# GpSimd's wide elementwise operations issued in three or four pieces, in a streaming encoder layer on eight cores

## The edit

Four helpers of GpSimd issue their operation in pieces; the signal that was on the one instruction is on the last piece. A build of 1152 columns becomes three of 384; a square of `ta` becomes four, one for each 128 features; the subtraction, the gain and the output gain on `vc` become four each, of 4 groups. Values, order and waits are as before.

```diff
             def build_wp(g0, g1):
                 for g in range(g0, g1):
-                    e.tensor_tensor(out=Wp[:, g * NTAB:(g + 1) * NTAB, :].rearrange("p m (s c) -> p (m s) c", s=4),
-                                    in0=wtab[:, 36 * g:36 * g + 36].unsqueeze(2).broadcast_to([128, 36, 32]),
-                                    in1=eye32.unsqueeze(1).broadcast_to([128, 36, 32]), op=ALU.mult).then_inc(g_wp, 1)
+                    for m in range(0, NTAB, 3):
+                        ins = e.tensor_tensor(out=Wp[:, g * NTAB + m:g * NTAB + m + 3, :].rearrange("p m (s c) -> p (m s) c", s=4),
+                                              in0=wtab[:, 36 * g + 4 * m:36 * g + 4 * m + 12].unsqueeze(2).broadcast_to([128, 12, 32]),
+                                              in1=eye32.unsqueeze(1).broadcast_to([128, 12, 32]), op=ALU.mult)
+                    ins.then_inc(g_wp, 1)
...
-                e.tensor_tensor(out=mb[:, :, :n], in0=ta[:, :, :n], in1=ta[:, :, :n], op=ALU.mult).then_inc(g_a2, 1)
+                for j in range(4):
+                    ins = e.tensor_tensor(out=mb[:, j, :n], in0=ta[:, j, :n], in1=ta[:, j, :n], op=ALU.mult)
+                ins.then_inc(g_a2, 1)
...
-                e.tensor_tensor(out=vc[:, :, :n], in0=vc[:, :, :n], in1=over_k(mean_t, n, 16), op=ALU.subtract).then_inc(g_sub, 1)
+                for g in range(0, 16, 4):
+                    ins = e.tensor_tensor(out=vc[:, g:g + 4, :n], in0=vc[:, g:g + 4, :n], in1=over_k(mean_t, n, 4), op=ALU.subtract)
+                ins.then_inc(g_sub, 1)
                 e.wait_ge(g_sub, c + 1)
-                e.tensor_tensor(out=vc[:, :, :n], in0=vc[:, :, :n], in1=over_u(PV_LNG, 0, 16, n), op=ALU.mult).then_inc(g_lng, 1)
+                for g in range(0, 16, 4):
+                    ins = e.tensor_tensor(out=vc[:, g:g + 4, :n], in0=vc[:, g:g + 4, :n], in1=over_u(PV_LNG, g, 4, n), op=ALU.mult)
+                ins.then_inc(g_lng, 1)
...
                 e.wait_ge(a_syc, c + 1)
-                e.tensor_tensor(out=vc[:, :, :n], in0=vc[:, :, :n], in1=over_u(PV_GC, 0, 16, n), op=ALU.mult).then_inc(g_gc, 1)
+                for g in range(0, 16, 4):
+                    ins = e.tensor_tensor(out=vc[:, g:g + 4, :n], in0=vc[:, g:g + 4, :n], in1=over_u(PV_GC, g, 4, n), op=ALU.mult)
+                ins.then_inc(g_gc, 1)
```

## The computation

```python
def _rglru(...):
    a = jnp.exp(log_a)
    mult = jnp.sqrt(jnp.maximum(-jnp.expm1(2.0 * log_a), 0.0))
    b_in = mult * i * xf
    # h = a_t * h + b_t over time
def _layer(...):
    z = _rmsnorm(x, norm_mix) @ w_in
    xr, gate, glu_v, glu_g = jnp.split(z, ...)
    xr_c, new_conv = _causal_dwconv(xr, conv_state, rnn_conv_w, rnn_conv_b)
    hr, new_h = _rglru(xr_c, ...)
    y_rnn = hr * jax.nn.gelu(gate)
    vc, new_dw = _causal_dwconv(glu_v * jax.nn.sigmoid(glu_g), dw_state, dw_w, dw_b)
    y_conv = jax.nn.silu(_layernorm(vc, ln_conv_g, ln_conv_b))
    x = x + jnp.concatenate([_rmsnorm(y_rnn, out_norm_rnn), _rmsnorm(y_conv, out_norm_conv)], -1) @ w_out
    return x + jnp.square(jax.nn.relu(_rmsnorm(x, norm_mlp) @ w_up)) @ w_down
```

## The kernel as it stood

| | |
|---|---|
| time, median of 2 runs | 946.67 us (945.75 to 947.58) |
| the profiled execution's own time | 949.72 us |
| its span, slowest core (core 2) | 948.2 us |
| spans of the eight cores | 936.1 to 948.2 us |
| TensorE matmuls busy | 827.4 us (87%), 5580 instructions |
| VectorE busy | 492.4 us (52%), 639 instructions |
| ScalarE busy | 429.9 us (45%), 636 instructions |
| GpSimd busy | 197.4 us (21%), 140 instructions |
| chain that ended last, by engine | PE 66%, DVE 12%, ACT 7%, issue 7%, DMA 6%, POOL 1% |

### Its profile

How to read it: one execution, slowest core, us unless ns; L and a number is a source line. 1 busy time by engine, 2 the same in 40 slices (tenths; PEclk the granted TensorE clock), 3 DMA queues, 4 the chain that set the end, 5 groups by cost and what they waited for, 6 DMA issues and landing times.

```text
span 948.2 us, 15547 instructions; the slowest of 8 cores (936.1 to 948.2 us)
## 1 busy us (share of the span) xinstructions
PE 827.4 (87%) x5580; PEld 475.9 (50%) x5580; DVE 492.4 (52%) x639; ACT 429.9 (45%) x636; POOL 197.4 (21%) x140
## 2 busy tenths in 40 slices
PE   1863979879793958988999999999999999999995
PEld 0431655646562636544555555555555555555553
DVE  6588386393936548646423564236632557225223
ACT  3561747738385546494314643046430572323201
POOL 4454024132141240333000130002200130001100
PEclk9995999989897889999999999999999999999998
DMA  8988899598866718979745596666955679549272
GB/s 255 302 144 94 88 140 158 107 145 106 124 105 101 144 56 207 174 205 196 239 134 153 143 285 218 178 170 140 279 181 178 171 170 293 164 143 223 44 207 79
DMA packets 65737, 157.42 MB, mean 166 GB/s; under 512 B 17152, under 2 KB 50816, under 8 KB 53632
## 3 DMA queue, kind: packets, MB, share of 16 engines
q1 hardware_dynamic: 56464, 117.15, 44.2%
q0 software_dynamic: 9200, 39.29, 28.3%
HBM read 178.27 MB, written 30.04 MB: 220 GB/s over the span
## 4 chain that ended last, share of the span: by engine, by line
PE 66%; DVE 12%; ACT 7%; issue 7%; DMA 6%; POOL 1%; SPq 0%; DVEq 0%; ACTq 0%; POOLq 0%
PE ps L589 22%; PE ps L568 20%; PE ps L378 9%; PE ps L482 6%; DVE ti L1010 5%; DMA xall<-xT 4%; PE ps L365 2%; PE ps L412 2%; ACT L606 2%; PE ps L462 2%; DMA r<-w_in_a 1%; DVE ti L1004 1%; ACT mb L683 1%; DVE hn L1084 1%; ACT ta L677 1%
## 5 line engine op out<-in xcount | busy, mean ns | idle before, releaser
L568 PE MATMUL ps<-hn,r 128*128 128x424 bf16 (+1 forms) x1280 | 235.4, 343 | 5.6 <-ACT mean_t L610 2.5
L589 PE MATMUL ps<-r 128*128 128x424 bf16 (+1 forms) x1280 | 233.6, 344 | 6.0 <-DVE r L1274 6.0
L589 PEld LDWEIGHTS ps<-r 128*128 128x128 bf16 x1280 | 125.5, 98 | 111.3 <-issue 9.4
L568 PEld LDWEIGHTS ps<-hn,r 128*128 128x128 bf16 x1280 | 124.9, 98 | 110.6 <-issue 8.9
L378 PE MATMUL ps<-hn,r 128*128 128x424 bf16 (+1 forms) x640 | 127.1, 359 | 29.5 <-DVE xcb L992 15.6
L1274 DVE TENSOR_TENSOR r<-r 128x424 bf16<-128x424 f32 (+1 forms) x120 | 86.6, 733 | 104.4 <-ACT r L916 104.2
L916 ACT ACTIVATE r<-ps 128x424 f32<-128x424 f32 (+1 forms) x160 | 81.6, 520 | 128.8 <-PE ps L568 109.8
L378 PEld LDWEIGHTS ps<-hn,r 128*128 128x128 bf16 x640 | 64.5, 102 | 87.0 <-issue 41.4
L1441 POOL TENSOR_TENSOR r<-r 128x424 bf16<-128x424 f32 (+1 forms) x40 | 44.7, 1118 | 299.1 <-ACT r L916 299.1
L1158 DVE TENSOR_TENSOR ps<-ps,rsH 128x424 f32<-128x424 f32 (+1 forms) x24 | 14.5, 605 | 95.7 <-PE ps L589 95.7
L1010 DVE TENSOR_TENSOR_SCAN ti<-ta,hcar,ti 128x416 f32<-128x416 f32 (+5 forms) x44 | 60.8, 1432 | 1.7 <-DVE ti L1004 1.6
(11 more groups left out here) (135 smaller groups left out, 928.5 us busy)
## 6 DMA issues: line engine op xcount, KB each, us to landing
r<-wup_b SPq DMA_DIRECT2D x30, 1024.0 KB, 12.2
r<-wdn_b SPq DMA_DIRECT2D x30, 1024.0 KB, 6.6
r<-w_up POOLq DMA_DIRECT2D x10, 1024.0 KB, 10.5
r<-w_dn POOLq DMA_DIRECT2D x10, 1024.0 KB, 8.0
xall<-xT SPq DMA_DIRECT2D x6, 1696.0 KB, 19.3
xall<-xT SPq DMA_DIRECT2D x4, 1680.0 KB, 22.2
wup_b<-w_up POOLq DMA_DIRECT2D x6, 1024.0 KB, 21.3
wdn_b<-w_dn POOLq DMA_DIRECT2D x6, 1024.0 KB, 16.4
```

What stands on the lines that cost most here:

```text
L568: ins = e.matmul(b[:, :n], lhsT=wu[U % 4][:, k, mi * 128:(mi + 1) * 128], rhs=hn[:, k, :n], start=(k == 0), stop=(k == 7))
L589: ins = e.matmul(b[:, :n], lhsT=wd[U % 3][:, k, :], rhs=hT[:, k, :n], start=(k == 0), stop=(k == 31))
```

## A guess before measuring

TensorE was taken to hold most of the run, with the change acting between stages in the first 420 us. Path terms summed to 3.8 us, counted as 2.5 after partial hiding in x's transfer: 949 us, range 937 to 956.

## Measured

New time over old: 1.012, so slower.

The kernel became slower: 958.99 us median of seven runs, against 947.72 us for the kernel before on the same chips. The ratio is 1.012, with a 95% interval of 1.0103 to 1.0137, so about 11.3 us were lost. The profiled execution took 959.36 us.

The account below looks back on a forecast made before the run.

Parts of the forecast that it names:

- one square, at 54.90 us: GpSimd's square on the path at 54.90 us: 3 more pieces, 0.5 us added.
- The other squares and gains: GpSimd's squares and gains off the path: said to end ahead of a table load or another wait, so counted at nothing.
- borders let nothing through: Band-weight builds, 64.15 to 81.4 us: VectorE's first scan held as long as GpSimd's stream lasts, none of seven borders admitting it.
- the strongest way to a faster kernel: Scan gets in at one of 23 borders, ends up to 16 us earlier; kernel about 937 us; three chances in ten.
- The price of a piece: Extra cost of each smaller GpSimd piece: taken as 0.15 us, between bounds of 0.03 and 0.36.
- The held scan: Eight band-weight builds that hold VectorE's scan: 16 more pieces on the path, 2.4 us added.
- The subtraction and gain on the chain: One subtraction with its multiply at 331.17 us, on the path: 6 more pieces, 0.9 us added.

## Review

### Why the prediction was wrong

The forecast was 949 us, with a range of 937 to 956; the kernel took 958.99.

**What made it slower.** GpSimd squares the decay of each job, and ScalarE's square root and VectorE's gate wait for it. In the kernel before, the square was one instruction of 2.9 us, and VectorE's long multiply of the normalised input, which became ready 1.0 to 1.9 us into it, had to wait for its end; the square root then ran beside the multiply. In four pieces, the multiply gets in when the running piece ends, and the other pieces wait about 3.4 us for it: the square takes 6.7 to 6.9 us in each of the jobs 1 to 4 (but for job 3 on core 6), and the square root runs alone behind both. Counted from the square's start, the gate comes 1.6 to 2.3 us later in each of them, 7.9 us over the four on core 3. TensorE's gap behind the gate grows with it (5.40 to 7.23 us in job 3), and the 32 matmuls behind that gap take 8.61 us instead of 7.28; the granted clock is 0.66 over the 14 us from that gate on, where it was 0.88. With the squares alone in pieces the kernel had a ratio of 1.0119 to the kernel before, the whole change 1.012 (the former lost one of the four jobs to a multiply that was late for another, unknown reason). With VectorE's multiply made to wait for the square, and everything else of the change kept, the ratio was 1.0031. So the order of these two instructions, with the clock that follows it, is the main cause, about 8 of 11 us. The parts alone, the squares 1.0119, the builds 1.0037, the layer norm and the gains 1.0003, add up to a little more than the 1.012 of the whole, which with intervals of 0.2% on each is hardly clear of noise. A likely reason is that the time is that of the slowest core: the mean span of the eight cores grew by 14.3 us in the profiled executions (940.6 to 954.9), the slowest by only 9.6. In the kernel before two cores lose some 4 us to late transfers of x (gates of job 2 at 187.23 and 185.63 us on cores 2 and 5, at 179.68 to 184.59 on the others); after the change all eight are at 186.59 to 189.88. How much of a transfer's lateness is hidden behind the longer square was not tried.

**The step that failed.** The prediction counted one square, at 54.90 us, with 3 pieces and 0.5 us, and let the others go: "The other squares and gains end ahead of a table load or another wait." For the gains that holds, as far as it was measured. For the squares of the jobs 1 to 4 it was true of one instruction of 2.9 us and not of what pieces become beside VectorE: they end 3.9 us later, past the table load, and ScalarE waited 3.93 us for the one of job 4. So a term was put at nothing that cost about 8 us. The rows to look at were VectorE's in the trace of the kernel before, around each square: the same multiply took 3.78, 5.46, 4.64, 4.83 and 5.33 us on core 3, which says that the four behind a square were waiting for it.

**The wrong general reading.** From one scan that got through none of seven borders between builds the prediction concluded that borders let nothing through. For the scan that nearly held again: of 23 borders it got in only at the last, so the strongest way to a faster kernel, about 937 us, did not come. But the multiply, a two-input operation of the same engine, got in at the next border each time. The trace of the kernel before already showed it, between two builds (core 3):

```profile
35.97 5.56 POOL L1337 TENSOR_TENSOR r<-rows 128x1152 bf16<-128x1152 f32 x1
...
35.77 3.78 DVE L1084 TENSOR_TENSOR hn<-xall,rsH 128x3392 bf16<-128x3392 f32 x1 [2.20 <-ACT rsH L612]
```

The multiply became ready while a build ran, went ahead of the next one, and that one took 5.56 us instead of 2.12. With the squares in two halves it got in when it was ready 1.05 us into the square (6.55 and 6.41 us in jobs 1 and 4) and not when it was ready 1.87 us into it, in the second half (3.10 us in jobs 2 and 3). The same builds thus have two answers to "does a border let VectorE in": yes for the multiply and for the four weight multiplies at the start, no for the scan but at the last border.

The Trainium skill, "SBUF — State Buffer", says in its section "Who interferes with whom" that a VectorE instruction with two SBUF inputs contends with a GpSimd instruction that reads SBUF, and in its section "SBUF: two separate sides" that whichever of the two starts first has the shared pair of ports for the whole instruction. The trace agrees for the multiply: it waited for the end of the 2.85 us square and, in pieces, for the end of one piece. By that rule a split asks anew at every piece who is first; the prediction asked this for the scan and not for the squares. For the scan the trace shows no such turn at 22 of 23 borders.

**The terms of the sum.** The price of a piece: 0.15 us was assumed; with nothing between, four pieces of the square took 3.28 us against 2.85 for one, 0.14 us for each added piece. The square of job 0, put at 0.5 us, took 0.8 us more (3.75 against 2.95), and with the squares alone in pieces the gate still came 6.22 us after its start, as before: the term reached nothing. The held scan: 16 added pieces were put at 2.4 us; the longest scan grew by 1.5 us and the four together by 2.0 on core 3, and with the builds alone in pieces the ratio was 1.0037 (1.0017 to 1.0057). The subtraction and gain on the chain, put at 0.9 us, had no effect that could be measured: 1.0003 (0.9984 to 1.0023) with those three alone in pieces.

### What to carry to other kernels

Splitting an instruction of GpSimd is not neutral even if no byte and no signal changes: each border is a place where a long two-input operation of VectorE can go first, and the signal behind the last piece then comes late by all of it. Before splitting, list the VectorE instructions that already run longer than their usual time beside the one to be split; these are the ones that may get in, and if the split one is on the path and they are not, keep it whole or order the two by a semaphore (here one wait brought back about 8 of 11 us). Splitting can pay only where the operation that gets in is the one on the path, and a trace should first show that this operation does get in at borders. Even then the gain can be lost again: the weight multiplies at the start got through the builds, TensorE's first large sum began 2.9 us earlier, and a later wait took it back.

### What the hardware showed that was not expected

- A scan that VectorE had begun beside a stream of GpSimd's builds got in at none of 7 borders (17.8 us for an operation of 1.06), and of 23 borders only at the last (19.3 us); it did not get in during the 0.58 us in which GpSimd only issued a DMA. A multiply of 3.7 us got in at the next border of a square each time, and between builds at the first border, or at the second when it had become ready only just before the first. So it is not GpSimd's instruction that makes the difference. What makes the scan different was not tried.
- With the multiply in between, a piece of 0.85 to 0.88 us took up to 4.36 us in the profile: the time of a GpSimd instruction includes the wait for VectorE. The kernel after, all pieces of the square on core 3 (ns min/median/max):

```profile
L1357 POOL TENSOR_TENSOR mb<-ta x40: 847/888/4356, 53.4 to 784.8; 128x416 f32<-128x416 f32 x16, 128x424 f32<-128x424 f32 x12, 128x420 f32<-128x420 f32 x8, 128x400 f32<-128x400 f32 x4
```

- In job 3 a longer idle stretch of TensorE cost more than itself: 1.8 us more of gap (7.23 against 5.40) were followed by 1.3 us more for the next 32 matmuls (8.61 against 7.28).
